# Norm factors as exp(-0.5 ln(x + eps)) on ScalarE instead of a root and a reciprocal

**Profiler page.** One profiled execution on the slowest core, in us unless ns is written; L12 is line 12 of the kernel. 1 busy time (PEld: TensorE's weight loads), 2 busy tenths in 40 slices (PEclk: granted clock), 3 DMA queues, 4 the chain that ended last, 5 costly groups with the idle time before them and its releaser, 6 DMA issues.

```text
span 1382.7 us, 29252 instructions
## 1 busy us (share of the span) xinstructions
PE 1356.9 (98%) x12204; PEld 1269.1 (92%) x12204; DVE 934.8 (68%) x1858; ACT 349.6 (25%) x798; POOL 28.5 (2%) x34
## 2 busy tenths in 40 slices
PE   9999999999999999999999999999999999999997
PEld 7899888999999987888887999999999779999997
DVE  3288442447885547768654789997676667999965
ACT  2124202341000022242332223331111433333311
POOL 0140000000002000000000000000000000000000
PEclk9999999999999999999998999999999999999999
DMA  9444344246544441331000344444544114444551
GB/s 372 165 143 154 117 146 161 75 153 224 181 161 175 165 141 62 122 123 61 3 4 9 117 155 151 159 159 178 184 153 168 61 50 150 153 171 165 181 185 62
DMA packets 57133, 190.71 MB, mean 138 GB/s; under 512 B 9232, under 2 KB 11536, under 8 KB 56752
## 3 DMA queue, kind: packets, MB, share of 16 engines
q1 hardware_dynamic: 50768, 180.93, 37.2%
q10 hardware_dynamic: 6240, 7.97, 1.7%
HBM read 187.82 MB, written 1.05 MB: 137 GB/s over the span
## 4 chain that ended last, share of the span: by engine, by line
PE 89%; DVE 8%; ACT 2%; issue 1%; DMA 0%; DVEq 0%; ACTq 0%; PEldq 0%
PE ps L2087 71%; PE ps L898 15%; PE ps L990 2%; DVE arena L1858 1%; DMA arena<-in_x_t 0%; DVE arena L949 0%; DVE arena L947 0%; DVE arena L952 0%; DVE arena L1846 0%; DVE arena L1653 0%; ACT arena L1455 0%; DVE arena L950 0%; DVE arena L958 0%; DVE rs L2572 0%; DVE arena L957 0%
## 5 line engine op out<-in xcount | busy, mean ns | idle before, releaser
L2087 PE MATMUL ps<-arena,ring 128*128 128x128 f32 (+6 forms) x3680 | 618.2, 319 | 2.9 <-PEq L857 0.8
L2087 PEld LDWEIGHTS ps<-arena,ring 128*128 128x128 f32 x3680 | 542.8, 191 | 50.8 <-issue 7.1
L2087 PE MATMUL ps<-arena 128*128 128x128 f32 (+11 forms) x4710 | 452.5, 265 | 7.0 <-ACT arena L1455 2.2
L2087 PEld LDWEIGHTS ps<-arena 128*128 128x128 f32 (+3 forms) x4710 | 411.5, 171 | 25.6 <-issue 10.6
L947 DVE TENSOR_TENSOR arena<-ring 128x512 f32<-128x512 f32 x120 | 82.7, 689 | 124.9 <-PE ps L2087 92.1
L898 PE MATMUL ps<-arena 128*128 128x136 f32 (+1 forms) x1216 | 151.0, 277 | 0.0
L898 PEld LDWEIGHTS ps<-arena 128*128 128x128 f32 x1216 | 144.2, 190 | 0.1
L921 ACT COPY arena<-ps 128x136 f32<-128x136 f32 (+2 forms) x92 | 24.6, 268 | 381.7 <-PE ps L2087 319.7
L898 PE MATMUL ps<-arena,ring 128*128 128x136 f32 (+1 forms) x912 | 116.4, 277 | 0.9 <-DVE arena L960 0.9
L898 PEld LDWEIGHTS ps<-arena,ring 128*128 128x128 f32 x912 | 110.0, 190 | 1.8 <-DVE arena L960 1.3
L1858 DVE SCALAR_TENSOR_TENSOR arena<-arena,cols 128x271 f32<-128x271 f32 (+3 forms) x176 | 82.8, 491 | 6.7 <-ACT arena L1420 3.5
(11 more groups left out here) (297 smaller groups left out, 988.0 us busy)
## 6 DMA issues: line engine op xcount, KB each, us to landing
ring<-in_stream SPq DMA_DIRECT2D x342, 512.0 KB, 3.9
consts<-in_consts ACTq DMA_DIRECT2D x1, 1420.0 KB, 12.6
arena<-in_mem_t ACTq DMA_DIRECT2D x1, 1024.0 KB, 7.2
res<-in_x_t ACTq DMA_DIRECT2D x1, 1024.0 KB, 18.4
out_t<-arena SPq DMA_DIRECT2D x4, 256.0 KB, 2.5
arena<-in_x_t ACTq DMA_DIRECT2D x3, 256.0 KB, 5.2
arena<-in_g ACTq DMA_DIRECT2D x1, 640.0 KB, 5.6
arena<-in_w ACTq DMA_DIRECT2D x2, 256.0 KB, 4.5
```

Source lines behind the costliest of these rows:

```text
L2087: return nc.tensor.matmul(out, lhs, rhs, start=start, stop=stop)
```

**Timings so far.**

| what | before |
|---|---|
| time, median of 3 runs (lowest, highest) | 1384.31 us (1384.2, 1385.95) |
| span of the profiled execution | 1382.7 us |
| TensorE products, busy | 1356.9 us (98%) |
| VectorE, busy | 934.8 us (68%) |
| ScalarE, busy | 349.6 us (25%) |
| reciprocals of rs at line 2572 | 10, 17.9 us, 1786 ns each |
| roots at line 2388 | 11, 5.3 us, 479 ns each |
| table loads at line 2388 (the roots) | 6, 7.7 us, 1283 ns each |

**Computes.**

```python
def rms_norm(x, g):
    xf = x.astype(jnp.float32)
    y = xf * lax.rsqrt(jnp.mean(xf * xf, axis=-1, keepdims=True) + RMS_EPS) * g.astype(jnp.float32)
    return y.astype(x.dtype)
...
    # in rwkv7_time_mix
    kk = heads(k * k_k)
    kk = kk / jnp.maximum(jnp.linalg.norm(kk, axis=-1, keepdims=True), 1e-12)
...
    mu = jnp.mean(y, axis=-1, keepdims=True)
    var = jnp.mean(jnp.square(y - mu), axis=-1, keepdims=True)
    y = ((y - mu) * lax.rsqrt(var + GN_EPS)).reshape(bsz, L, C) * lnx_g.astype(f32) + lnx_b.astype(f32)
...
    # in second_block, for each layer; at its end the final norm
    h = h + mix_out
    h = h + conv_glu_ffn(rms_norm(h, norm_ffn_g[layer]), ffn_up[layer], ffn_conv_w[layer],
                         ffn_conv_b[layer], ffn_down[layer])
return rms_norm(h, final_norm_g)[:, N_META:, :]
```

**Modification.** Each norm factor is made by two ScalarE passes, Ln with the eps as its bias and Exp with the scale -0.5, and the reciprocals on VectorE are gone; where a squared factor is wanted (rs2), Exp has the scale -1.0 and both steps leave VectorE. The head norm of the time mix reads its sums straight from PSUM, stands ahead of the copy upper(4) in ScalarE's order, and has no VectorE step left. Table sets are named at chosen places with preload_act_table_set. The diff, cut to its core:

```diff
--- before.py
+++ after.py
@@ -1221,7 +1221,7 @@
             last.then_inc(y_pe.sem, 1)
             solve(4)
             answer(4)
-            y_dve.wait(pe, "inv_a")
+            y_act.wait(pe, "inv_a")
             spread_a(0)
             pe.wait_ge(o_copied, NC)
             mm(ps[:, 0, :], const("centre"), r_y[:, :, PART_B]).then_inc(y_pe.sem, 1)
...
-            root(6, L, which=9)
+            root(6, slice(0, L), which=9)
+            nc.scalar.preload_act_table_set("sigmoid_and_others")
             dve2.wait(act, "wa_summed")
             act2m.reach(f(twa[0:64, :], twa[0:64, :], ACT.Tanh), "tw")
...
             for i in range(4):
                 if i == 3:
+                    nc.scalar.preload_act_table_set("natural_log_exp_and_others")
...
             dve2.wait(act, "kk_floor")
-            act2m.reach(f(s16a, s16a, ACT.Sqrt), "kk_root")
+            link(f(s16a, s16a, ACT.Ln))
+            act2m.reach(f(s16a, s16a, ACT.Exp, scale=-0.5), "kk_root")
...
             ffn_scalar(act, f, root, "ffa", 0, 10)
+            nc.scalar.preload_act_table_set("natural_log_exp_and_others")
             residual_scalar(act, f, "ffa_down", ("kv_g", 0), seven=0)
-            root(7, L, which=11)
+            root(7, slice(0, L), which=11)
             for name in ("sb_k", "sb_q"):
                 for i in range(SEVEN[name].i0, 4):
                     keep_first_product(act, name, i)
-            nc.scalar.preload_act_table_set("natural_log_exp_and_others")
             for t in range(KT + 2):
                 stick_scalar(act, f, t)
             residual_scalar(act, f, "sb_o", ("ffn_g", 8), seven=1)
             ffn_scalar(act, f, root, "ffb", 1, 12)
-            nc.scalar.preload_act_table_set("sqrt_and_others")
+            nc.scalar.preload_act_table_set("natural_log_exp_and_others")
             residual_scalar(act, f, "ffb_down", ("fin_g", 0), seven=0)
-            root(4, L2, which=13)
+            root(4, slice(0, L2), which=13)
...
-            def root(name, part):
-                y_dve.wait(act, "var_" + name)
-                f(s16a[0:16, part], s16a[0:16, part], ACT.Sqrt).then_inc(y_act.sem, 1)
-            f(small[0:16, 60:61], small[0:16, 0:1], ACT.Sqrt)
+            def inverse(name, bank, part, t):
+                y_pe.wait(act, "sum_" + name)
+                link(f(s16a[0:16, part], ps[0:16, bank, 0:t], ACT.Ln, bias=gn_eps_c[0:16, :], scale=1.0 / 64))
+                f(s16a[0:16, part], s16a[0:16, part], ACT.Exp, scale=-0.5).then_inc(y_act.sem, 1)
...
             squared_a(3)
+            inverse("a", 7, PART_A, TA)
             upper(4)
-            root("a", PART_A)
             answer(4)
             y_pe.wait(act, "centred_b")
             f(y_sq[:, :, PART_B], ps[:, 0, :].rearrange("p (n t) -> p n t", n=KT), ACT.Square).then_inc(y_act.sem, 1)
-            root("b", PART_B)
+            inverse("b", 4, PART_B, TB)
...
@@ -1637,8 +1640,6 @@
             dve2.reach(last, "rk")
             pe2.wait(dve, "kk_sum")
             dve2.reach(ts(s16a, ps[:, 5, 0:L], 1e-24, None, ALU.max), "kk_floor")
-            act2m.wait(dve, "kk_root")
-            dve2.reach(v.reciprocal(s16a, s16a), "kk_inv")
...
             gate_a(2)
             gate_a(3)
             lower(4)
-            variance("a", 7, PART_A, TA)
-            inverse("a", PART_A)
...
-            def root(bank, t, scale=1.0, which=0):
+            def root(bank, at, scale=1.0, which=0):
 
                 act.wait_ge(summed, which)
-                f(rs[:, 0:t], ps[:, bank, 0:t], ACT.Sqrt, bias=eps_c, scale=scale).then_inc(rooted, 1)
+                link(f(rs[:, at], ps[:, bank, 0:at.stop - at.start], ACT.Ln, bias=eps_c, scale=scale))
+                f(rs[:, at], rs[:, at], ACT.Exp, scale=-0.5).then_inc(rooted, 1)
 
             for i in range(3):
                 act.dma_start(merged[:, 2 * i:2 * i + 2, :], x_t[:, 2 * i:2 * i + 2, :]).then_inc(ld_x[i], 16)
             act.dma_start(consts[:, 0:3 * P], consts_d[:, 0:3 * P]).then_inc(ld_c, 16)
+            nc.scalar.preload_act_table_set("natural_log_exp_and_others")
             for i in range(4):
                 act.wait_ge(ld_x[i], 16)
                 ins = f(sq[:, 2 * i:2 * i + 2, :], merged[:, 2 * i:2 * i + 2, :], ACT.Square)
             ins.then_inc(sqd, 1)
             act.wait_ge(init_done, 1)
-            root(0, S, which=1)
+            root(0, slice(0, S), which=1)
             act.dma_start(memn, mem_t).then_inc(ld_m, 16)
             act.dma_start(consts[:, 3 * P:], consts_d[:, 3 * P:N_CONSTS]).then_inc(ld_rest, 16)
...
-            root(6, S, scale=2.0, which=3)
+            root(6, slice(0, S), scale=2.0, which=3)
             for i in range(5, GATES):
                 keep_first_product(act, "gate", i)
                 gate_up(i - 1)
             gate_up(GATES - 1)
+            nc.scalar.preload_act_table_set("natural_log_exp_and_others")
...
             def root_ym(hh):
-                act.wait_ge(summed, 6 + hh)
-                f(rs[:, HALVES[hh]], ps[:, 6 + hh, 0:P], ACT.Sqrt, bias=eps_c).then_inc(rooted, 1)
+                root(6 + hh, HALVES[hh], which=6 + hh)
...
             for i in range(UH // 2, FF // 2):
                 keep_first_product(act, "upq", i)
+                if i == UH // 2 + 1:
+                    tail_pe.wait(act, "hf_summed")
+                    link(f(rs2, ps[:, 7, 0:S], ACT.Ln, bias=eps_c))
+                    f(rs2, rs2, ACT.Exp, scale=-1.0).then_inc(tail_act.sem, 1)
...
-            def inverse_root(which, t):
+            def inverse_root(which):
                 dve.wait_ge(rooted, which)
-                link(v.reciprocal(rs[:, 0:t], rs[:, 0:t]))
 
             def residual_yf():
-                inverse_root(8, S)
...
-                if i == UH // 2 + 1:
-                    tail_pe.wait(dve, "hf_summed")
-                    link(ts(rs2, ps[:, 7, 0:S], EPS, None, ALU.add))
-                    link(v.reciprocal(rs2, rs2))
```

More of the change, by code:

```diff
@@ L338, in program @@
         yg_done, res_up = sem("y_scaled"), sem("res_updated")
-        tail_act = Steps(sem("tail_act"), "out:16 hm:12 mem_v:1 ym_sq0:2 ym_scaled0:1 ym_sq1a:1 hf0:8 ym_sq1:1 ym_scaled1:1 hf1:8 hf_sq:2")
+        tail_act = Steps(sem("tail_act"), "out:16 hm:12 mem_v:1 ym_sq0:2 ym_scaled0:1 ym_sq1a:1 hf0:8 ym_sq1:1 ym_scaled1:1 hf1:8 hf_sq:2 rs2:1")
         tail_dve = Steps(sem("tail_dve"), "out_added:1 res_out:4 hm_added:1 mem_turned:2 mem_done:1 "
@@ L583, in program @@
         act2m = Marks(sem("time_mix_act"), "tw heads_kept g1_parts_kept tg tg1 tg1_moved kk_squared kk_root")
-        dve2 = Marks(sem("time_mix_dve"), "wa_summed rk kk_floor kk_inv kkn")
+        dve2 = Marks(sem("time_mix_dve"), "wa_summed rk kk_floor kkn")
         pool2 = Marks(sem("time_mix_pool"), "heads_scaled wa_scaled g2_filled")
@@ L589, in program @@
         y_pe = Steps(sem("y_pe"), "centred_a:4 sum_a:1 spread_a0:1 centred_b:1 spread_a1:1 sum_b:1 spread_a2:1 spread_a3:1 spread_b:1")
-        y_act = Steps(sem("y_act"), "squared_a:4 root_a:1 squared_b:1 root_b:1")
-        y_dve = Steps(sem("y_dve"), "gated_a:4 var_a:1 inv_a:1 gated_b:1 var_b:1 inv_b:1")
+        y_act = Steps(sem("y_act"), "squared_a:4 inv_a:1 squared_b:1 inv_b:1")
+        y_dve = Steps(sem("y_dve"), "gated_a:4 gated_b:1")
         TA, TB = META + CH * (NC - 2), CH
@@ L758, in second_tensor @@
             value_block(2, 3, (ev["lora"], GB + 16))
-            dve2.wait(pe, "kk_inv")
+            act2m.wait(pe, "kk_root")
             def spread_kk(n, slot, freed):
@@ L794, in second_tensor @@
             first_outputs(0, PART_A, False, 0, 2)
-            y_dve.wait(pe, "inv_b")
+            y_act.wait(pe, "inv_b")
             for n in range(KT):
@@ L1378, in last_value @@
                 lora_kept(23, 2)
-            chunk_scalar(act, last_value)
+            chunk_scalar(act, link, last_value)
             act.dma_start(stick_mask, consts_d[:, N_CONSTS:]).then_inc(ld_mask, 16)
@@ L1406, in ffn_scalar @@
         def ffn_scalar(act, f, root, name, layer, which):
-            root(4, L - tokens(name).start, which=which)
+            root(4, slice(0, L - tokens(name).start), which=which)
             uu, cu = uu_of[name], cu_of[name]
@@ L1427, in ffn_scalar, with chunk_scalar @@
                     keep_partial_sum(act, name + "_up", m + 1, 3)
-        def chunk_scalar(act, last_value):
+        def chunk_scalar(act, link, last_value):
             f, cp = nc.scalar.activation, nc.scalar.copy
@@ L1554, in second_vector @@
             hn = hnp[:, :, 1:L + 1]
-            inverse_root(9, L)
+            inverse_root(9)
             for i in range(4):
@@ L1668, in gate @@
                 tt(kkn[:, ns, part], src, gg[:, ns, part], ALU.mult).then_inc(y_dve.sem, 1)
[L1670 to L1676, removed]
             def outputs(src, part, ns):
@@ L1688, in outputs_a @@
                 outputs(ps[:, SPREAD_A[i], 0:2 * TA].rearrange("p (n t) -> p n t", n=2), PART_A, slice(2 * i, 2 * i + 2))
```

(40 more changed lines are left out.)

**Estimate beforehand.** The prediction took TensorE, busy for 98% of the span, to bound the kernel. Its terms, 1.3 + 1.3 + 0.6 + 1.0 + 0.3 = 4.5 us won, gave 1379.8 us, in a range of 1377.9 to 1382.4.

**Effect.** The edit saved 0.53% of the run time.

The changed kernel takes 1376.59 us (median of 4, 1376.45 to 1376.94) against 1384.26 us (1380.15 to 1385.95) for the kernel before on the same chip: a ratio of 0.9947, 95% interval 0.9929 to 0.9965. The spans of the two profiled executions differ by 1382.7 - 1375.1 = 7.6 us, so their traces can be laid beside each other.

What follows compares the result with a forecast made beforehand.

Steps and rivals of the forecast that it cites:

- what TensorE idles, a list of short waits: Whole kernel: only TensorE waits that a norm factor ends last, and the stretch after its last product, can be won.
- The wait for the head norm: Time mix: TensorE waits 1.0 us for the narrow reciprocal; the factor is made while TensorE solves, so 1.0 us goes.
- The end: After the last sum, root, 1.78 us of reciprocal and output run with nothing overlapping; the swap gives 1.3 us.
- The hand-over between the blocks: A 1.76 us reciprocal leads to scaled copies that TensorE waits 1.3 us for; nearly all of that goes.
- Exp was priced at the root's 0.48 us: Each norm on ScalarE: Exp costs 0.48 us for 260 tokens like the root; the factor comes about 1.3 us sooner.
- The memory residual: A table load of 1.28 us and a reciprocal leave the chain; TensorE's 0.6 us wait is the limit.
- The weight sums ahead of the feed-forward layers: They hold TensorE 0.9 us behind a late VectorE, which now has less to do; perhaps 0.3 us goes.
- Ln and Exp may not share the table: At four paying places, two loads per norm cost up to 10.3 us, giving about 1390 us; chance of slower 0.05.
- the forecast places: The end, block hand-over, memory residual, head norm and weight sums: 1.3 + 1.3 + 0.6 + 1.0 + 0.3 = 4.5 us.

**Why the prediction was right in its direction and wrong in its size.**

The main cause of the measured gain: the change removes one wait of 1.0 us on TensorE, for the reciprocal of the time mix's head norm, and with it some ten microseconds at a granted clock of 0.5 that followed. The 318 products behind the wait took 49.67 us before and 44.67 us after. With the head norm alone made by Ln and Exp, and every other norm left as it was, the kernel took 1378.68 us against 1384.62: 5.9 us of the 7.7 that the whole change gives. With the whole change but the head norm put back it took 1382.66 us. That it is TensorE standing idle, and not the reciprocal or VectorE, is shown by two more runs: in the kernel before, products whose result nobody reads, put into the wait, took it to 1380.58 us although the factor came no sooner and the filling ran 0.8 us too long; in the changed kernel, the same two ScalarE passes placed behind two copies brought back a wait of 1.4 us, the stretch at 0.50 and 1384.5 us, without any reciprocal. Why the clock fell after this wait, and not after the two shorter ones ahead of it, no run shows; and with the wait filled, one traced execution still has a shorter dip 12 us later, without a wait ahead of it.

Point by point:

- The prediction took what TensorE idles, a list of short waits, for all that the change could win, besides the stretch after the last product. This is the step that failed. The wait for the head norm was priced at its own 1.0 us, and the clock behind it had no term; with the clock, the wait was worth 6 us. The profile's page before already had the sign: one slice of 40 with the digit 8 in the row of the granted clock, and a mean clock of 0.994 on a core that is 98% busy. Busy time at half clock looks like work.
- The Trainium skill, page "TensorE: Matmul & The Clock Gate", section "Part 1: The HAM clock gate", says that "the default state is throttled, and activity releases the throttle", with a lower state of half the clock. The two levels agree with the trace, 1.00 and 0.50.
- The fall is not the same in every execution. Of 26 executions of the kernel before, four with a mean clock of 0.996 or 0.997 took 1381.05 to 1381.77 us, the 22 with 0.993 or 0.994 took 1384.04 us and more. The four are some 3 us shorter and not 5, so by an estimate from these times their clock fell for a shorter stretch; they have no trace.
- The end: 1.3 us forecast, 1.44 found. The hand-over between the blocks: 1.3 forecast, 1.35 found. Exp was priced at the root's 0.48 us and took 0.42. Here the mechanism and the size were right. These shares are read from the two traces side by side; no run changed one of these places alone.
- The memory residual, where a table load and a reciprocal left the chain: the prediction took TensorE's wait of 0.6 us there for the limit. That was wrong; the place gave 1.33 us. The list of waits counted 0.60 us, and the products behind it ran at the pace of ScalarE's copies, which the list doesn't count.
- The weight sums ahead of the feed-forward layers: 0.3 us forecast, nothing found; the wait is 0.9 us before and after. Taking the norm's reciprocal off VectorE did not make it earlier there.
- "Ln and Exp may not share the table": this was kept as the way to slower and set aside because the loaded set is named for both functions. It happened, but at none of the places that were to pay: the third norm loaded a table for Ln and another for Exp (1.28 us each), which cost 0.7 us, and the load put behind the last gate held up copies that TensorE waits for, 1.4 us. The sum had no term for a load at a wrong place. With both loads moved the kernel took 1374.28 us. The Trainium skill, page "ScalarE: Activation LUTs", section "Table sets: the hidden batching unit", counts one load for Ln and then Exp; this trace shows two where the set for both had not been loaded ahead of them, and none where it had.

Put together, by the spans of the two profiled executions: the forecast places gave 1.44 + 1.35 + 1.33 + 0.80 = 4.9 us where 4.5 were forecast, the input's DMA and the table loads took back 0.16 + 2.14 = 2.3, and the clock gave 5.0. That the places' sum came so near is in part luck: the memory residual gave twice its term and the weight sums nothing. Without the clock the change would have won 2.6 us by this booking, so the direction would have held, but with about half of the forecast size.

**What to carry to other kernels.**

Ahead of adding up a bound engine's waits, read its granted clock in windows: a short wait on TensorE that stands ahead of a stretch at half the clock can be worth the wait and half of that stretch, and here filling it with idle products or making its factor earlier paid. Not every short wait is one of these, since two others of 0.59 and 0.78 us stayed and the clock held; a run that fills or removes the wait alone tells. A list of waits can count too little where the consumer is let go item by item, as it did here with 0.60 of 1.33 us; lay the same instructions of two traces beside each other, or count how long they take undisturbed. A table load is part of the order of its engine: name the set ahead of the first function that it serves, and put the load where the next instruction on that engine isn't waited for.

**What the runs showed of the hardware that was not expected.**

- From 742 to 750 us TensorE of the kernel before waited 0.59, 0.78 and 1.01 us with products between; without the last of these, or with it filled, the clock held at 1.00 at that place. The lower clock came some 3 us after the wait had ended, when TensorE was already busy again, and lasted about 10 us (granted 1.00 from 750 to 752 us, 0.68 from 752 to 754, 0.50 from 754 to 762, 0.76 from 762 to 764).
- With the wait filled, the profiled execution has a dip of about 3.5 us (0.93 from 760 to 762 us, 0.50 from 762 to 764, 0.71 from 764 to 766) although TensorE had been busy without a break since 749 us.
- The fall is not the same each time: with the wait in place, three of ten executions of one kernel (0.997 to 0.999) and four of 26 of another (0.996 or 0.997) had a higher mean clock than the rest (0.993 to 0.995).
- Two ScalarE passes over 260 tokens (0.48 and 0.42 us) replace a root and a reciprocal of 0.48 and 1.78 us. The page "ScalarE: Activation LUTs" of the Trainium skill, section "What ACT_TABLE_LOAD costs", gives 1283 ns for a load and about 1380 ns more for a drain with each switch; the trace has the 1.28 us, the next pass starts 0.02 us behind it (117.12 + 1.28 against 118.42), and the load starts 0.02 us behind the pass ahead of it (118.42 + 0.47 against 118.91), so the second part doesn't show here.
